# A decoder block's FFN: transposed input of the second half by DMA, and another order of the closing norm

**Profiler page.** How to read it: one execution, slowest core, us unless ns; L and a number is a source line. 1 busy time by engine, 2 the same in 40 slices (tenths; PEclk the granted TensorE clock), 3 DMA queues, 4 the chain that set the end, 5 groups by cost and what they waited for, 6 DMA issues and landing times.

```text
span 765.2 us, 11293 instructions; the slowest of 8 cores (757.1 to 765.2 us)
## 1 busy us (share of the span) xinstructions
PE 724.0 (95%) x3972; PEld 333.5 (44%) x3972; DVE 272.5 (36%) x451; ACT 233.8 (31%) x483; POOL 95.8 (13%) x171
## 2 busy tenths in 40 slices
PE   3787799899999999999999999999999999999996
PEld 1343344344444454444444444444444444444442
DVE  3156163155554786121212125553212121213333
ACT  5444443255334664111111123322111111112111
POOL 3401000010100323222221110000111111100000
PEclk9999799999999999999999999999999999999998
DMA  8979545444312899967775531111545555401111
GB/s 205 244 170 177 142 110 122 106 71 70 68 29 42 155 194 173 177 109 115 122 113 83 77 62 48 41 50 67 99 72 74 76 82 76 63 1 56 55 56 55
DMA packets 38535, 74.78 MB, mean 98 GB/s; under 512 B 4417, under 2 KB 14785, under 8 KB 38482
## 3 DMA queue, kind: packets, MB, share of 16 engines
q0 software_dynamic: 21600, 44.57, 36.3%
q1 hardware_dynamic: 16882, 29.50, 13.3%
HBM read 99.70 MB, written 10.53 MB: 144 GB/s over the span
## 4 chain that ended last, share of the span: by engine, by line
PE 88%; DMA 4%; ACT 3%; DVE 2%; issue 2%; SPq 1%; DVEq 0%; ACTq 0%
PE bank L346 56%; PE bank L561 20%; PE bank L518 6%; PE bank L398 3%; DMA sb_g4mem<-gd 2%; PE bank L353 1%; PE bank L487 1%; DMA sb_y<-x 1%; ACT sb_zb L593 1%; DVE sb_xnT L782 1%; ACT sb_tmpA L616 0%; SPq L321 0%; ACT L599 0%; DVE sb_gt L799 0%; DVE sb_zb L772 0%
## 5 line engine op out<-in xcount | busy, mean ns | idle before, releaser
L346 PE MATMUL bank<-sb_xn2T,sb_wr 128*128 128x512 bf16 x1408 | 304.2, 379 | 0.0
L346 PEld LDWEIGHTS bank<-sb_xn2T,sb_wr 128*128 128x128 bf16 x1408 | 137.8, 98 | 166.1
L561 PE MATMUL bank<-sb_w_down,sb_actb 128*128 128x512 bf16 x704 | 153.4, 379 | 0.0
L951 DVE TENSOR_TENSOR sb_actb<-bank,sb_sring 128x512 bf16<-128x512 f32 x88 | 60.9, 692 | 237.1 <-PE bank L346 236.4
L737 ACT ACTIVATE sb_sring<-bank 128x512 f32<-128x512 f32 x88 | 52.6, 598 | 243.1 <-PE bank L346 243.1
L561 PEld LDWEIGHTS bank<-sb_w_down,sb_actb 128*128 128x128 bf16 x704 | 68.6, 98 | 81.4
L346 PE MATMUL bank<-sb_xnT,sb_wr 128*128 128x512 bf16 (+1 forms) x448 | 88.4, 351 | 1.8 <-DVE sb_y L901 1.8
L346 PE MATMUL bank<-sb_xnT,sb_w_out 128*128 128x512 bf16 (+1 forms) x320 | 62.3, 346 | 7.9 <-DVE sb_gt L799 4.3
L346 PEld LDWEIGHTS bank<-sb_xnT,sb_wr 128*128 128x128 bf16 x448 | 38.7, 98 | 49.5 <-issue 6.5
L223 POOL DMA_DIRECT2D sb_wr<-w_gate x44 | 23.2, 528 | 279.4 <-PE bank L346 279.4
L518 PE MATMUL bank<-sb_w_out,sb_y 128*128 128x512 bf16 x256 | 56.9, 379 | 0.1
(11 more groups left out here) (87 smaller groups left out, 463.4 us busy)
## 6 DMA issues: line engine op xcount, KB each, us to landing
sb_wr<-w_gate POOLq DMA_DIRECT2D x44, 256.0 KB, 3.4
sb_wr<-w_up POOLq DMA_DIRECT2D x44, 256.0 KB, 4.3
sb_g4mem<-gd SPq DMA_DIRECT2D x64, 135.0 KB, 3.6
sb_y<-x SPq DMA_DIRECT2D x16, 512.0 KB, 10.6
sb_h<-x POOLq DMA_DIRECT2D x16, 512.0 KB, 7.3
out<-sb_h SPq DMA_DIRECT2D x16, 512.0 KB, 2.6
sb_w_down<-w_down POOLq DMA_DIRECT2D x22, 256.0 KB, 6.3
sb_wr<-w_in POOLq DMA_DIRECT2D x12, 256.0 KB, 5.7
```

The lines of the kernel that those rows point to most:

```text
L346: mm = pe.matmul(bank[:, 0:ncol], w[:, k, :], src[:, k, col0:col0 + ncol], start=(k == 0), stop=(k == KD - 1))
L561: mm = pe.matmul(banks[bank_d(g) + dh][:, :], actb[:, f, j * 128:(j + 1) * 128], w_down[:, f, dh * 512:(dh + 1) * 512], start=(f == 0), st ...
L951: dve.tensor_tensor(out=actb[:, f, t2 * 512:(t2 + 1) * 512], in0=bank_u(n)[:, :], in1=sring[n % 2][:, :], op=ALU.mult).then_inc(s_act, 1)
```

**Timings so far.**

- time, median of 3 runs (lowest to highest): 767.69 us (765.44 to 790.21)
- the profiled execution's own time: 766.82 us
- its span on the slowest core: 765.2 us
- the other cores: 757.1 to 763.9 us
- TensorE matmul busy: 724.0 us (95%), 3972 instructions
- VectorE, ScalarE, GpSimd busy: 272.5 us, 233.8 us, 95.8 us
- last matmul's end: 757.73 us

**Reference program.**

```python
def rms_norm(x, g):
    xf = x.astype(jnp.float32)
    y = xf * lax.rsqrt(jnp.mean(xf * xf, axis=-1, keepdims=True) + RMS_EPS)
    return (y * g.astype(jnp.float32)).astype(x.dtype)

def swiglu(xn, w_gate, w_up, w_down):
    a = jnp.einsum("btd,df->btf", xn, w_gate)
    u = jnp.einsum("btd,df->btf", xn, w_up)
    return jnp.einsum("btf,fd->btd", jax.nn.silu(a) * u, w_down)

h = jnp.concatenate([meta, x], axis=1)
mix = mixer(rms_norm(h, pre_mix_norm), ...)     # projections, two convolutions, output projection
h = h + rms_norm(mix, post_mix_norm)
ff = swiglu(rms_norm(h, pre_ffn_norm), w_gate, w_up, w_down)
h = h + rms_norm(ff, post_ffn_norm)
return h[:, N_META:, :]
```

**Patch.** In the second half, the normed tiles are transposed by a DMA of SyncE's queue from `xn[i % 2]` into `xn2T`, in place of TensorE's transposes and VectorE's copies; the DMAs of tiles 8 and 9 are issued once the last up projection of the first half is done, the others between the stores, and the norm of tile i + 2 waits for the transfer of tile i. The closing norm of each FFN tile is now in another order: first PSUM times the weight, in two halves, then one operation per half with rstd and residual. The squares go to a tile of their own, `sq_junk`, so ScalarE no longer waits for the residual of the tile before. The last tile is stored in two halves.

```diff
+    sq_junk = sb(ffn, "sq_junk", [128, D], BF16)
+    d_tr = [sem("d_tr%d" % i) for i in range(2)]
 # sp_prog
+        def xn2_tr(i):
+            sp.wait_ge(s_fn, i + 1)
+            sp.dma_start_transpose(out=xn2T[:, :, (i - 8) * 128:(i - 7) * 128], in_=xn[i % 2][:, :]).then_inc(
+                d_tr[i % 2], 16)
+
+        sp.wait_ge(s_bu, 2 * NF)
+        xn2_tr(8)
+        xn2_tr(9)
         for i in range(NT):
-            sp.wait_ge(s_res, i + 1)
-            sp.dma_start(out=out_d[i * 128:(i + 1) * 128, :], in_=h[:, i, :]).then_inc(d_out, 16)
-        sp.wait_ge(d_out, 16 * NT)
+            if 10 + i < NT:
+                xn2_tr(10 + i)
+            if i < NT - 1:
+                sp.wait_ge(s_res, 2 * i + 2)
+                sp.dma_start(out=out_d[i * 128:(i + 1) * 128, :], in_=h[:, i, :]).then_inc(d_out, 16)
+            else:
+                for dh in range(2):
+                    sp.wait_ge(s_res, 2 * i + dh + 1)
+                    sp.dma_start(out=out_d[i * 128:(i + 1) * 128, dh * 512:(dh + 1) * 512],
+                                 in_=h[:, i, dh * 512:(dh + 1) * 512]).then_inc(d_out, 16)
 # pe_prog
                     elif hf == 1 and q < 4:
-                        pe.wait_ge(s_x2T, 16)
+                        pe.wait_ge(d_tr[0], 32 * t2 + 32)
+                        pe.wait_ge(d_tr[1], 32 * t2 + 32)
                         pe.wait_ge(s_post, 2 * (NT + 8) if q >= 2 else 2 * (NT + 6))
...
-                if hf == 0:
-                    for i in range(8, NT):
-                        if j == max(0, i - 9):
-                            xn2_tr(i)
 # act_prog
         def xn2_norm(i):
             act.wait_ge(d_h[i], 16)
-            if i >= 2:
+            if i >= 10:
+                act.wait_ge(d_tr[i % 2], 16 * (i // 2 - 4))
+            elif i >= 2:
                 act.wait_ge(s_tr2, i - 1)
...
-                if hf * 8 + j >= 1:
-                    act.wait_ge(s_res, hf * 8 + j)
-                post_stats(NT + hf * 8 + j, bank_d(hf * 8 + j), t1_tok, G_SH, G_ST, G_STD)
+                post_stats(NT + hf * 8 + j, bank_d(hf * 8 + j), sq_junk, G_SH, G_ST, G_STD)
 # dve_prog
+        def post_ffn(p, bank0):
+            i = p % NT
+            def times_gain(dh):
+                cols = slice(dh * 512, (dh + 1) * 512)
+                dve.tensor_tensor(out=t1_tok[:, cols], in0=banks[bank0 + dh][:, :], in1=gain_b[:, cols],
+                                  op=ALU.mult).then_inc(s_post, 1)
+            dve.wait_ge(s_psq, 2 * p + 1)
+            times_gain(0)
+            dve.wait_ge(s_psq, 2 * p + 2)
+            dve.tensor_tensor(out=scol(G_ST + i), in0=scol(G_SH + 2 * i), in1=scol(G_SH + 2 * i + 1),
+                              op=ALU.add).then_inc(s_psum, 1)
+            times_gain(1)
+            dve.wait_ge(s_pstd, p + 1)
+            dve.reciprocal(scol(G_RS + i), scol(G_STD + i)).then_inc(s_prs, 1)
+            dve.wait_ge(s_prs, p + 1)
+            dve.wait_ge(s_post, 2 * p + 2)
+            for dh in range(2):
+                cols = slice(dh * 512, (dh + 1) * 512)
+                dve.scalar_tensor_tensor(out=h[:, i, cols], in0=t1_tok[:, cols], scalar=scol(G_RS + i),
+                                         in1=h[:, i, cols], op0=ALU.mult, op1=ALU.add).then_inc(s_res, 1)
...
-                    for i2 in range(8, NT):
-                        if j == max(0, i2 - 9):
-                            xn2_copy(i2)
...
-                post_norm(NT + i, bank_d(i), t1_tok, G_SH, G_ST, G_STD, G_RS)
-                dve.wait_ge(s_post, 2 * (NT + i) + 2)
-                dve.tensor_tensor(out=h[:, i, :], in0=h[:, i, :], in1=t1_tok[:, :], op=ALU.add).then_inc(s_res, 1)
+                if i >= 1:
+                    dve.wait_ge(s_res, 2 * i)
+                post_ffn(NT + i, bank_d(i))
```

More of the change, by code:

```diff
@@ L336, in sp_prog @@
         sp.dma_start(out=gain_b[:, :], in_=gains_d[3:4, :].partition_broadcast(128)).then_inc(d_gb, 16)
-        for i in range(NT):
-            sp.wait_ge(s_res, i + 1)
-            sp.dma_start(out=out_d[i * 128:(i + 1) * 128, :], in_=h[:, i, :]).then_inc(d_out, 16)
-        sp.wait_ge(d_out, 16 * NT)
+        def xn2_tr(i):
[5 more added lines that the diff above has]
+        xn2_tr(9)
+        for i in range(NT):
+            if 10 + i < NT:
[8 more added lines that the diff above has]
+                                 in_=h[:, i, dh * 512:(dh + 1) * 512]).then_inc(d_out, 16)
+        sp.wait_ge(d_out, 16 * (NT + 1))
     def pe_prog(pe):
@@ L709, in post_stats @@
                 act.wait_ge(s_mix if p < NT else s_down, 2 * i + dh + 1)
+                if p > NT:
+                    act.wait_ge(s_psq, 2 * p - 1 + dh)
                 act.activation(out=dst[:, dh * 512:(dh + 1) * 512], in_=banks[bank0 + dh][:, :], func=AF.Square,
@@ L929, in xn2_copy @@
             dve.wait_ge(s_tr2, i + 1)
-            if i >= 8:
-                dve.wait_ge(s_bu, 4 * NF // 2)
             tp = banks[6 + i % 2][:, :].bitcast(BF16).rearrange("p (k t) -> p k t", k=KD)
```

**Forecast.** The prediction took TensorE to bound the kernel around the change; 3.6 us for the transposes plus 1.2 us at the end, 4.8 us off about 767 us, gave 762.3 us, in a range of 757.5 to 768.5 us.

**After the run.** Change in run time: -0.61%.

The changed kernel against the kernel before, on the same chip, gives a ratio of 0.9939, 95% interval 0.9916 to 0.9963: 0.6% less, or 4.7 us of 767. The interval in microseconds is 2.8 to 6.4. The time after is 763.16 us, median of 7 executions (761.74 us the lowest); before it is 789.58 us, median of 7 (765.44 us the lowest). Those two medians can't be divided by each other, as 4 of the 7 executions before and 3 of the 7 after ran at a lower clock on a die; the ratio leaves these out.

A forecast was written before the change was run, and what follows sets the result against it.

The forecast's parts named there:

- what is gained behind the last matmul: After the last matmul: reordered closing norm 0.9 us less, last store half as large 0.3 us less, together 1.2 us.
- The transposes cost TensorE 0.89 + 6 x 0.45 = 3.6 us: Second half's FFN input: eight transposes stand in TensorE's chain of waits; moving them to the DMA queue takes out 3.6 us.
- A transfer lands in an estimated 3 to 6 us and is hidden: First half's down projections: each 256 KB transposing transfer has some 9 us, so it and the waiting norm stay hidden.
- The closing norm gets 0.9 us shorter: After the last matmul: weight product overlaps the root, then two operations of about 0.7 us; about 761.3 instead of 762.2.
- The store in halves gives 0.3 us: End of the kernel: the last store is half as large and starts behind one already left; an estimated 0.3 us.
- The whole sum: Whole kernel: 3.6 us from the transposes plus 1.2 us at the end, 4.8 us off about 767 us.
- At 12 us a transfer TensorE would wait 24 us and the time would be about 786 us: Start of second half: slow transfers end about 550 us, matmuls want them at 526; slower by over 2% given 0.09.

**Why the prediction was right in the main, and which of its terms failed.**

The forecast was 762.3 us, within 2%, from a sum of 4.8 us; the measured ratio is 0.9939 (0.9916 to 0.9963), 4.7 us less, and the time 763.16 us. **The main cause is shown: TensorE is the engine on the path, and 3.57 us of its time went away with the transposes.** "The stage" below is the stretch from the first half's first down matmul to the end of the span; it holds all that the change touches and is 315.1 us before and 309.8 us after. With the transposes put back on TensorE and all else kept, the stage took 313.9 us instead of 309.8 and the ratio to the kernel before was 0.9992 (0.9977 to 1.0007); TensorE's part is 3.57 us of that difference, and the rest lies behind the last residual, its cause open. With only the transposes moved it was 0.9959 (0.9945 to 0.9974).

**The step that failed is the size of what is gained behind the last matmul.** The forecast put it at 1.2 us, 0.9 for the closing norm and 0.3 for the store; it measured 1.7 us, 1.10 and 0.60.

- *The transposes cost TensorE 0.89 + 6 x 0.45 = 3.6 us.* Right. From the first down matmul to the last matmul's end it takes 307.65 us before and 304.07 us after, on all eight cores.
- *A transfer lands in an estimated 3 to 6 us and is hidden.* Right: 3.1 us (median; 3.0 to 4.7), the last in place some 20 us early. With the transfers left out altogether TensorE's 304.07 us stayed as they were.
- *The closing norm gets 0.9 us shorter.* Mis-sized: it is 1.10 us (4.44 to 3.34 us from the last matmul to the last residual). The part that failed is the overlap. The forecast counted 0.3 us of the product with the weight as hidden behind the root and about 0.4 us as exposed. The reciprocal in fact starts only 0.18 us later behind the last matmul than before (1.61 against 1.43 us), so some 0.5 of the product's 0.68 us is hidden, behind the small sum's end and the root on ScalarE.
- *The store in halves gives 0.3 us.* Mis-sized: it is 0.60 us between the two traces from last residual to end of span, and 0.55 us when the changed kernel's last tile was stored in one piece again. Some 0.5 us of it is the transfer itself, as half the size lands in 2.1 us instead of 2.6. But with TensorE's transposes put back the same split gave only about 0.2 us. The transfers there also landed in 2.1 us, and the time between landing and the span's end had grown. Why is open.
- *The whole sum.* In the stage it is 5.3 us against 4.8. The interval of the ratio, 2.8 to 6.4 us, can't tell the two apart; the trace of the stage can. That the ratio gives 4.7 us, nearer to the forecast than the stage does, is luck.
- *At 12 us a transfer TensorE would wait 24 us and the time would be about 786 us.* The condition did not arise. A kernel that does each transfer four times in a row took 796.69 us, a ratio of 1.0407 (1.0393 to 1.0422). It does not test 12 us, as a tile took 14.0 us there (eight from 451.03 to 562.83 us). That the transfers' end sets the time is borne out: on the slowest core TensorE went on 36.1 us later than undisturbed, right behind the last landing, and lost about 2.2 us more in matmuls at a lower granted clock behind the stop, 38.3 us in all. The working left two things out, which partly cancel: the last tile is wanted only after the first 16 gate matmuls, 3.5 us into the second half, and the lower clock.

**What to carry to other kernels.**

In this kernel, where TensorE works without a gap, time taken off it came back one for one in the end time, but only its own: eight transposes of eight blocks were worth 3.57 us, and nothing that ScalarE or VectorE saved meanwhile counted (with the new closing norm and TensorE's transposes, its part of the stage stayed at 307.65 us). What stands behind the last matmul is the other place where small savings count whole, and there a different order of the same arithmetic (the part that doesn't need the statistics first) gave 1.10 us, and a smaller last store 0.55. Where cores start a stage up to 10 us apart, judge a change of half a per cent on the stage's length on every core, beside the ratio of whole times. When a transfer is put into an in-order engine's wait, ask what else that engine has behind the wait. And do not add up an engine's waits as costs: in the kernel with each transfer done four times, TensorE's 11.5 us of waits for banks only took the place of waiting for the last tile.

**What was not expected of the hardware.**

- The Trainium skill, page "DMA: Bandwidth & Descriptors", section "DMA Transpose (X-bar)", says that only the hardware-generated queues may do the plain transposing DMA, and for 2-byte types; this kernel does both so, from SyncE's queue and in bf16. What it costs in packets is seen in the DMA counts: with the transfers 9,456 packets on that queue in the first half's down projections, 7 stores of 144 packets and 8 transfers among them, so (9,456 - 1,008) / 8 = 1,056 per transfer of 256 KB, all of them under 512 B (8,592 such packets there after, 144 before). A 512 KB store has 144. All the same, the DMA share there was 0.35 after and 0.16 before, and no matmul was slower: 352 took 75.97 us.
- With the last store in halves, the span ended 0.24 us after the last landing with the whole change (759.17 + 2.1 to 761.5 us), and about 0.6 us after it when the DMA transposes were not in the kernel, on all eight cores of two such kernels. No run here shows why.
- After a stop of 17.9 us TensorE came back at a granted clock of 0.50, and was at 1.00 again after 6 us. Behind the stops of 4.6 and 3.1 us before it, 44 matmuls took 12.2 and 11.3 us instead of 9.50, at a granted clock of 0.78 and 0.86 in those stretches.
